# Splitting a 512-column matmul with stationary weights into two of 256 columns

## The chip, the cores and the metric

The kernel runs on one core of a Trainium2 chip. The metric is the device time of one execution in microseconds (us), as the median of several runs. TensorE (PE, with its weight loads listed apart as PEld) does the matmuls, ScalarE (ACT), VectorE (DVE) and GpSimd (POOL) do the elementwise work, and SyncE (SP) issues most transfers.

## The reference, cut to what matters

One encoder layer over 256 rows of 2048 numbers, in float32. Nearly all of the arithmetic is in six products with weight matrices that are read once from memory:

```
h = rmsnorm(x, norm_mix_pre[l])
proj = h @ w_in[l]
...
y_ssm = ssd_mixer(...) @ w_ssm_out[l]
y_attn = dsa_mixer(...) @ w_attn_out[l]
...
x = x + rmsnorm(merged @ w_mix_out[l], norm_mix_post[l])
h = rmsnorm(x, norm_ffn_pre[l])
x = x + rmsnorm(conv_ffn(h, w_up[l], conv_ffn_w[l], conv_ffn_b[l], w_down[l]), norm_ffn_post[l])
```

## The kernel before

Each product is done in a split precision. Of the activations a tile such as `h_s` holds, for every block of 128 input channels, 512 columns: 256 of a rounded high part (one for each row of the input) and then 256 of the low part, the rest. Of the weights ACT writes the high part `w_hi` (L527) and DVE the low part `w_lo` (L914). The product is the sum of high by high, high weights by low activations, and low weights by high activations; low by low is left out.

Weights arrive in pieces that the code calls halves. A ring of four slots (`c % 4`) holds their high and low parts. PE waits for `lo_done` (DVE has written the low part of this half), works through the half, and counts `half_used`, for which ACT waits before it writes the slot anew.

There are two forms of work on a half:

- `half` keeps the weights stationary and moves the activations. For each of two output banks (`t`) it takes two blocks of input channels (`k`). A matmul of `w_hi` over all 512 columns of the block writes the first 256 columns of the bank (high by high) and the last 256 (high by low) together, and a matmul of `w_lo` over the 256 high columns adds to the last 256. That is four matmuls of 512 columns and four of 256 in each half, in the order high, high, low, low for each bank. When a tile of output is complete, ACT and DVE add the two parts of the bank.
- `wide_half` keeps a 128-row block of activations stationary and moves 512 columns of weights: six matmuls of 512 columns in each half.

`half` serves most of `w_in` (its queries and B, C and x parts with `h_s`, 440 halves) and all of `w_up` (with `o_s`, 256 halves), 696 in all; `wide_half` serves the rest. The order of the work is written out by hand, in loops over groups of tiles; nothing schedules it later. Small matmuls and transposes of the state-space and attention branches stand between the halves. In the trace each matmul has one row on PE and one weight load on PEld. Lines L1507 and L1510 are the matmuls of `half`, and L1518 those of `wide_half`.

Of the kernel before, what the change touches and what calls it, by code (L numbers as in the profile page):

```python
# [31 lines left out]
P = 128  # L32
T = 256
# [90 lines left out]
def build(nc, x, norm_mix_pre, norm_mix_post, norm_ffn_pre, norm_ffn_post, w_in, b_gate, conv_xbc_w,  # L124
# [3 lines left out]
    with ctx:  # L128
# [9 lines left out]
        def place(name, shape, dt, at):  # L138
            size = 2 if dt == BF16 else 4
            for s in shape[1:]:  # L140
                size *= s
            at = (at + 31) // 32 * 32
            assert at + size <= ARENA, name
            return nc.alloc_sbuf_tensor_at(name, shape, dt, offset=base + at), at + size
# [3 lines left out]
        raw, at = place("raw", [P, 4, 4, 256], F32, RR)  # L148
        w_hi, at = place("w_hi", [P, 4, 2, 256], F32R, at)
        w_lo, at = place("w_lo", [P, 4, 2, 256], F32R, at)  # L150
        gate_bias, _ = place("gate_bias", [P, WIDE], F32, at)
        tmp, at = place("tmp", [P, 2, T], F32, at)
        par, at = place("par", [P, PAR_COLS], F32, at)
        ident, at = place("ident", [P, P], F32, at)
        ones, at = place("ones", [P, P], F32, at)
        tri, at = place("tri", [P, P], F32, at)
        eps, at = place("eps", [P, 8], F32, at)
        stat, at = place("stat", [P, 3, 16], F32, at)
        mt_b, _ = place("mt_b", [P, 2, 3 * P], F32, at)
        both, _ = place("both", [P, 2, WIDE], F32, at)  # L160
        sq, at = place("sq", [P, 2, T], F32, at)
        sq_sum, at = place("sq_sum", [P, T], F32, at)
        prob_t1, _ = place("prob_t1", [P, 3 * P], F32, at)
        rms, at = place("rms", [P, T], F32, at)
        rstd, at = place("rstd", [P, T], F32, at)
        yn, at = place("yn", [P, 2, T], F32, at)
        sum_hi, at = place("sum_hi", [P, T], F32R, at)
        sum_lo, at = place("sum_lo", [P, T], F32R, at)
# [11 lines left out]
        junk, at = place("junk", [P, 2, 2 * WIDE], F32, RY)  # L180
        mix_rows, at = place("mix_rows", [KT, P], F32, at)
        par_rows, at = place("par_rows", [P, 6, P], F32, at)
        skip2, at = place("skip2", [32, 2], F32, at)
        x_rows, at = place("x_rows", [P, 2, D], F32, RY + 32 * K)
        x_again, at = place("x_again", [P, 2, D], F32, RY)
        mix_gain, at = place("mix_gain", [P, D], F32, at)
        mix_junk, at = place("mix_junk", [P, WIDE], F32, at)
        diag2, _ = place("diag2", [P, 2, P], F32, at)
        ffn_gain, at = place("ffn_gain", [P, D], F32, RH + 16 * K)
        ffn_junk, _ = place("ffn_junk", [P, WIDE], F32, at)  # L190

        k_idx, at = place("k_idx", [P, T], F32, RY + 48 * K)
        dt_w, at = place("dt_w", [P, T], F32, at)
        dtv, at = place("dtv", [64, 9, T], F32, at)
        cs, at = place("cs", [64, T], F32, at)
        assert at <= RY + 64 * K
        small, at = place("small", [64, 4], F32, RY + 20 * K)
        q_idx, at = place("q_idx", [P, 2, 2, T], F32, at)
        rel, at = place("rel", [P, 2, 3 * P], F32, at)
        assert at <= RY + 32 * K  # L200

        k_t, at = place("k_t", [P, KVH, T], F32, RG)
        v_tok, at = place("v_tok", [P, KVH, T], F32, at)
        cs_rows, at = place("cs_rows", [P, HPG, 3 * P], F32, at)
        dw_tok, at = place("dw_tok", [P, 2, P], F32, at)
        ncs_tok, at = place("ncs_tok", [P, 2, HEADS], F32, at)
        score, at = place("score", [P, 3 * P], F32, at)
        best, at = place("best", [P, 2, 8], F32, at)
        prob, at = place("prob", [P, 2, 3 * P], F32, at)
        prob_t0, at = place("prob_t0", [P, 3 * P], F32, at)  # L210
        stats, at = place("stats", [P, 2, 8], F32, at)
        q_st, at = place("q_st", [P, 2, T], F32, at)
        k_st, at = place("k_st", [P, T], F32, at)
        v_st, at = place("v_st", [P, T], F32, at)
        dt_st, at = place("dt_st", [P, 2, HPG], F32, at)
        ncs_st, at = place("ncs_st", [P, 2, HPG], F32, at)
        assert at <= RG + 32 * K, at - RG

        xc, at = place("xc", [P, GX, T], F32, RY)
        bc, at = place("bc", [P, 2, T], F32, at)  # L220
        zs, at = place("zs", [P, GX, T], F32, at)
        yx, at = place("yx", [P, GX, T], F32, at)
        xdt, at = place("xdt", [P, 2, 4 * P], F32, at)
        cb, at = place("cb", [P, 3 * P], F32, at)
        dec, at = place("dec", [P, 2, 3 * P], F32, at)
        mt, at = place("mt", [P, 2, 3 * P], F32, at)
        upad, at = place("upad", [P, 2, T + 4], F32, at)
        cc, at = place("cc", [P, 2, T], F32, at)
        th, at = place("th", [P, 2, T], F32, at)
# [3 lines left out]
        fpad, at = place("fpad", [P, 2, 2, T + 4], F32, RH)  # L233
        fcc, at = place("fcc", [P, 2, T], F32, at)
        fg, at = place("fg", [P, T], F32, at)
        fa, at = place("fa", [P, T], F32, at)
# [3 lines left out]
        bank = [ctx.enter_context(nc.psum_tensor(f"bank{b}", [P, 512], F32)) for b in range(8)]  # L240
# [1260 lines left out]
        def _(pe):  # L1501
            def half(i, per, c, src, k0, b0, b1, start):

                pe.wait_ge(lo_done, i * per + (c + 1))
                for t, b in enumerate((b0, b1)):
                    for k in range(2):
                        pe.matmul(bank[b][:], w_hi[:, c % 4, k, P * t:P * t + P], src[:, k0 + k, :],  # L1507
                                  start=start and k == 0, stop=False, skip_group_check=True)
                    for k in range(2):
                        last = pe.matmul(bank[b][:, T:2 * T], w_lo[:, c % 4, k, P * t:P * t + P], src[:, k0 + k, 0:T],  # L1510
                                         start=False, stop=True, skip_group_check=True)
                last.then_inc(half_used, 1)

            def wide_part(c, src, kt, b, t):
# [25 lines left out]
            def mm(o, a, b, start=True):  # L1540
                return pe.matmul(o, a, b, start=start, stop=True, skip_group_check=True)  # L1541
# [32 lines left out]
            for p in range(1, 8):  # L1574
                if p >= 2:
                    pe.wait_ge(tile_out, 2 * p - 2)
                for j in range(8):
                    b = 2 * (p % 2)
                    half(0, 0, 8 * p + 8 + j, h_s, 2 * j, b, b + 1, j == 0)
                    if (p, j) == (3, 6):  # L1580
                        pe.wait_ge(dt_step, 17)
                        for s in range(2):
                            pe.transpose(misc[:, P * s:P * s + P], dt_w[:, P * s:P * s + P], ident[:])
                        for s in range(2):
                            last = pe.transpose(misc[:, T + 64 * s:T + 64 * s + 64], cs[:, P * s:P * s + P],
                                                ident[0:64, 0:64])
                        last.then_inc(misc_ready, 1)
                    if p >= 4 and j == 0:
                        pe.wait_ge(misc_read, 1 + 4 * (p - 4))
                        for t in range(2):  # L1590
                            q = q_idx[:, p % 2, t, :]
                            for c0, c1, q0 in ((0, P, 0), (P, 3 * P, P)):
                                for r in range(2):
                                    at = slice(64 * r, 64 * r + 64)
                                    last = mm(bank[IDX_BANK[2 * t + r]][:, c0:c1], q[at, q0:q0 + P],
                                              k_idx[at, 0:c1 - c0], c0 == 0)
                            last.then_inc(misc_ready, 2)
                    if (p, j) == (7, 6):
                        pe.wait_ge(par_in, 16 * PAR_LOADS)
                        pe.wait_ge(skip_rows, 1)  # L1600
                        pe.wait_ge(misc_read, 1 + IDXH)
                        for b in range(4):
                            pe.transpose(bank[6][:, P * b:P * b + P], par_rows[:, b, :], ident[:])
                        rest = PAR_ROWS - 4 * P
                        pe.transpose(bank[7][:, 0:rest], par_rows[0:rest, 4, :], ident[0:rest, 0:rest])
                        pe.transpose(bank[7][:, P:P + 32], par_rows[0:32, 5, :], ident[0:32, 0:32]).then_inc(par_mm, 1)
# [159 lines left out]
            for kt in range(4):  # L1766
                for t in range(2):
                    last = mm(bank[4 + kt][:, P * t:P * t + P], gained[:, t, P * kt:P * kt + P], diag2[:, t, :], False)
# [18 lines left out]
            for t in range(2):  # L1787
                last = mm(bank[4][:, P * t:P * t + P], ones[:], diag2[:, t, :], t == 0)
# [44 lines left out]
```

## Time and profile before

| | |
|---|---|
| time of 3 runs | median 1806.31 us (1805.87 to 1806.9) |
| span of the profiled execution, first to last instruction | 1804.8 us |
| PE busy | 1785.5 us (99% of the span) |
| PEld busy | 1518.9 us (84%) |
| DVE, ACT, POOL busy | 1311.5, 1099.8, 167.6 us |
| granted clock of TensorE, mean of the span | 0.999 |

The profiled execution has no time of its own beside its span; the median of the runs is 1.5 us above that span. Matmuls are pipelined, so the duration of one matmul in the trace contains a tail that overlaps the next ones; what a matmul costs in a stream is the distance from its start to the next start.

### The profile page before, as it was taken

The numbers are of one execution on the slowest core, as the hardware profiler recorded it, in microseconds if no ns is written. First come the engines' busy times: TensorE is split into PE (matmuls) and PEld (weight loads), VectorE is DVE, ScalarE is ACT, GpSimd is POOL, SyncE is SP. The second block draws the span as 40 slices with busy tenths as digits, with TensorE's granted clock in tenths as the row PEclk, the third lists the DMA queues.
The fourth block names the chain that finished last, engine by engine and source line by source line (L and its number), as shares of the span: only waits on it lengthen the run. The fifth ranks groups of instructions, "written<-read, shape, count | busy, mean of one in ns | idle before, by whom it ended". The sixth has DMA issues, their size and how long they took to land.

```text
span 1804.8 us, 34203 instructions
## 1 busy us (share of the span) xinstructions
PE 1785.5 (99%) x9487; PEld 1518.9 (84%) x9487; DVE 1311.5 (73%) x2444; ACT 1099.8 (61%) x2154; POOL 167.6 (9%) x233
## 2 busy tenths in 40 slices
PE   7999999999999999999999999999999999999998
PEld 6888888888888888888888888888888888888886
DVE  6766688888888788788856555555887888875555
ACT  5555566667666666667755455455766666666443
POOL 2000001110110110111100000001111111110000
PEclk9999999999999999999999999999999999999999
DMA  7756665665666665666666666876566666666664
GB/s 222 213 167 188 182 183 174 205 189 173 197 188 193 178 200 162 197 198 199 203 203 188 195 189 188 222 229 200 163 189 190 190 188 189 189 187 191 194 194 160
DMA packets 360519, 345.05 MB, mean 191 GB/s; under 512 B 29121, under 2 KB 287313, under 8 KB 359825
## 3 DMA queue, kind: packets, MB, share of 16 engines
q1 hardware_dynamic: 355120, 325.14, 60.6%
q0 software_dynamic: 5312, 19.23, 3.4%
q8 instruction: 28, 0.46, 0.1%
q14 instruction: 27, 0.21, 0.0%
q10 hardware_dynamic: 32, 0.01, 0.0%
HBM read 342.13 MB, written 2.16 MB: 191 GB/s over the span
## 4 chain that ended last, share of the span: by engine, by line
PE 98%; DVE 1%; ACT 1%; DMA 0%; issue 0%; SPq 0%; DVEq 0%; ACTq 0%
PE bank L1518 39%; PE bank L1507 36%; PE bank L1510 18%; PE bank L1541 3%; PE bank L1650 0%; DMA x_rows<-in_x 0%; PE bank L1628 0%; DVE out_t L1483 0%; PE bank L1555 0%; DVE w_lo L914 0%; PE bank L1713 0%; ACT w_hi L527 0%; PE bank L1757 0%; DVE fcc L1371 0%; ACT L833 0%
## 5 line engine op out<-in xcount | busy, mean ns | idle before, releaser
L914 DVE TENSOR_TENSOR w_lo<-raw,w_hi 128x512 fp32r<-128x512 f32 x1224 | 864.6, 714 | 435.4 <-ACT w_hi L527 424.0
L527 ACT ACTIVATE w_hi<-raw 128x512 fp32r<-128x512 f32 x1224 | 760.1, 628 | 481.3 <-PE bank L1518 272.5
L1507 PE MATMUL bank<-h_s,w_hi 128*128 128x512 f32 x1760 | 559.4, 399 | 0.0
L1510 PEld LDWEIGHTS bank<-h_s,w_lo 128*128 128x128 f32 x1760 | 330.6, 188 | 78.3
L1510 PE MATMUL bank<-h_s,w_lo 128*128 128x256 f32 x1760 | 346.3, 278 | 0.0
L1507 PE MATMUL bank<-o_s,w_hi 128*128 128x512 f32 x1024 | 322.5, 396 | 1.1 <-DVE w_lo L914 0.8
L1518 PE MATMUL bank<-w_hi,y_s 128*128 128x512 f32 x1024 | 316.7, 389 | 0.0
L1507 PEld LDWEIGHTS bank<-h_s,w_hi 128*128 128x128 f32 x1760 | 268.6, 189 | 4.2 <-issue 2.7
L1518 PE MATMUL bank<-w_hi,h_s 128*128 128x512 f32 x832 | 262.0, 391 | 0.3 <-DVE w_lo L914 0.3
L1510 PEld LDWEIGHTS bank<-o_s,w_lo 128*128 128x128 f32 x1024 | 192.4, 188 | 45.5
L1518 PEld LDWEIGHTS bank<-w_hi,y_s 128*128 128x128 f32 x1024 | 192.2, 188 | 39.8
L1510 PE MATMUL bank<-o_s,w_lo 128*128 128x256 f32 x1024 | 201.3, 278 | 0.0
L1518 PE MATMUL bank<-w_lo,y_s 128*128 128x512 f32 x512 | 199.2, 389 | 0.0
L1518 PEld LDWEIGHTS bank<-w_hi,h_s 128*128 128x128 f32 x832 | 156.5, 188 | 33.0 <-DVE w_lo L914 0.7
L1518 PE MATMUL bank<-w_lo,h_s 128*128 128x512 f32 x416 | 162.2, 390 | 0.0
L1507 PEld LDWEIGHTS bank<-o_s,w_hi 128*128 128x128 f32 x1024 | 155.9, 189 | 1.5 <-DVE w_lo L914 1.0
L1518 PEld LDWEIGHTS bank<-w_lo,y_s 128*128 128x128 f32 x512 | 96.1, 188 | 19.9
L534 ACT ACTIVATE tmp<-bank 128x256 f32<-128x256 f32 x174 | 57.3, 381 | 76.7 <-PE bank L1510 76.7
L1518 PEld LDWEIGHTS bank<-w_lo,h_s 128*128 128x128 f32 x416 | 78.3, 188 | 15.3
L511 POOL TENSOR_TENSOR fpad<-fpad,rstd 128x256 f32<-128x256 f32 x64 | 53.0, 850 | 304.9 <-DVE fpad L920 283.5
L1518 PE MATMUL bank<-w_hi,o_s 128*128 128x512 f32 x256 | 79.5, 389 | 0.0
L1103 DVE SCALAR_TENSOR_TENSOR cc<-upad,par,cc 128x256 f32<-128x256 f32 x144 | 59.0, 480 | 0.0
(225 smaller groups left out, 1242.0 us busy)
## 6 DMA issues: line engine op xcount, KB each, us to landing
raw<-in_w_in SPq DMA_DIRECT2D x576, 256.0 KB, 3.0
raw<-in_w_up SPq DMA_DIRECT2D x256, 256.0 KB, 3.2
raw<-in_w_ssm_out SPq DMA_DIRECT2D x128, 256.0 KB, 3.4
raw<-in_w_down SPq DMA_DIRECT2D x128, 256.0 KB, 3.4
raw<-in_w_attn_out SPq DMA_DIRECT2D x64, 256.0 KB, 3.5
raw<-in_w_mix_out SPq DMA_DIRECT2D x64, 256.0 KB, 3.6
cs_rows<-cs_dram POOLq DMA_DIRECT2D x16, 512.0 KB, 5.1
cs_rows<-cs_dram POOLq DMA_DIRECT2D x16, 256.0 KB, 6.3
```

The lines of the kernel that those rows point to most:

```text
L511: pool.tensor_tensor(u, u, rstd[:], ALU.mult).then_inc(u_scaled, 1)
L527: act.activation(w_hi[:, c % 4, :, :], raw[:, slot, 2 * m:2 * m + 2, :], ACT.Copy).then_inc(hi_done, 1)
L534: act.activation(tmp[:, n % 2, :], bank[b][:, 0:T], ACT.Copy).then_inc(main_out, 1)
L914: dve.tensor_tensor(w_lo[:, c % 4, :, :], raw[:, (c // 2) % 4, 2 * (c % 2):2 * (c % 2) + 2, :], w_hi[:, c % 4, :, :].bitcast(F32), ALU.sub ...
L1103: ins = dve.scalar_tensor_tensor(out=cc[:, t, :], in0=upad[:, t, n:n + T], scalar=col("xbc_w", tile[t] + n * 48), in1=cc[:, t, :], op0=ALU ...
L1507: pe.matmul(bank[b][:], w_hi[:, c % 4, k, P * t:P * t + P], src[:, k0 + k, :], start=start and k == 0, stop=False, skip_group_check=True)
L1510: last = pe.matmul(bank[b][:, T:2 * T], w_lo[:, c % 4, k, P * t:P * t + P], src[:, k0 + k, 0:T], start=False, stop=True, skip_group_check= ...
L1518: last = pe.matmul(bank[b + t][:], src[:, kt, at + P * t:at + P * t + P], w, start=kt == 0 and w is hi and at == 0, stop=True, skip_group_ ...
L1541: return pe.matmul(o, a, b, start=start, stop=True, skip_group_check=True)
```

## The change

In `half` the matmul of `w_hi` over 512 columns becomes two of 256 columns with the same weights, one over the high and one over the low activations. The matmul of `w_lo` stays at 256 columns, and now follows the two of its own block, so that the order within a bank is by block: high, high, low, then high, high, low. All three have the same stop flag; the first matmul into a bank alone has the start flag.

```
                 for t, b in enumerate((b0, b1)):
                     for k in range(2):
-                        pe.matmul(bank[b][:], w_hi[:, c % 4, k, P * t:P * t + P], src[:, k0 + k, :],
-                                  start=start and k == 0, stop=False, skip_group_check=True)
-                    for k in range(2):
-                        last = pe.matmul(bank[b][:, T:2 * T], w_lo[:, c % 4, k, P * t:P * t + P], src[:, k0 + k, 0:T],
-                                         start=False, stop=True, skip_group_check=True)
+                        hi = w_hi[:, c % 4, k, P * t:P * t + P]
+                        low = w_lo[:, c % 4, k, P * t:P * t + P]
+                        for w, at, to in ((hi, 0, 0), (hi, T, T), (low, 0, T)):
+                            last = pe.matmul(bank[b][:, to:to + T], w, src[:, k0 + k, at:at + T],
+                                             start=start and k == 0 and w is hi and at == 0, stop=True,
+                                             skip_group_check=True)
                 last.then_inc(half_used, 1)
```

On PE, at the head of the loop over the products with `w_up` (`o_s` are the activations, `bank0` and `bank1` the two output banks, the register operation works out what the next half waits for), there stand before:

```order
L1507 MATMUL bank0<-o_s_73,w_hi_50 128x512 x2
L1510 MATMUL bank0<-o_s_73,w_lo_51 128x256 x2
L1507 MATMUL bank1<-o_s_73,w_hi_50 128x512 x2
L1510 MATMUL bank1<-o_s_73,w_lo_51 128x256 x2
L1504 REGISTER_ALU
```

and now, at the same place:

```order
L1510 MATMUL bank0<-o_s_73,w_hi_50 128x256 x2
L1510 MATMUL bank0<-o_s_73,w_lo_51 128x256
L1510 MATMUL bank0<-o_s_73,w_hi_50 128x256 x2
L1510 MATMUL bank0<-o_s_73,w_lo_51 128x256
L1510 MATMUL bank1<-o_s_73,w_hi_50 128x256 x2
L1510 MATMUL bank1<-o_s_73,w_lo_51 128x256
L1510 MATMUL bank1<-o_s_73,w_hi_50 128x256 x2
L1510 MATMUL bank1<-o_s_73,w_lo_51 128x256
```

A half has 12 matmuls in place of 8, all of 256 columns, and still 3072 columns in all. The instructions of ACT, DVE and SP stand as before.

## Rows read from the trace of the kernel before

**Rows 1.** The page: busy us of each engine, share of the span, instructions.

```profile
PE 1785.5 (99%) x9487; PEld 1518.9 (84%) x9487; DVE 1311.5 (73%) x2444; ACT 1099.8 (61%) x2154; POOL 167.6 (9%) x233
```

**Rows 2.** The chain that ended last, shares of the span by line.

```profile
PE bank L1518 39%; PE bank L1507 36%; PE bank L1510 18%; PE bank L1541 3%; PE bank L1650 0%; DMA x_rows<-in_x 0%; PE bank L1628 0%; DVE out_t L1483 0%; PE bank L1555 0%; DVE w_lo L914 0%; PE bank L1713 0%; ACT w_hi L527 0%; PE bank L1757 0%; DVE fcc L1371 0%; ACT L833 0%
```

**Rows 3.** Waits of the whole span: us in total, times, longest.

```profile
DVE w_lo L914 <- ACT w_hi L527: 424.0, 653, 1.9
...
ACT w_hi L527 <- PE bank L1510: 199.6, 273, 2.5
...
PE bank L1507 <- DVE w_lo L914: 0.8, 1, 0.8
```

**Rows 4.** Groups by line: count, busy us, mean ns of one, idle before.

```profile
L1507 PE MATMUL bank<-h_s,w_hi 128*128 128x512 f32 x1760 | 559.4, 399 | 0.0
L1510 PE MATMUL bank<-h_s,w_lo 128*128 128x256 f32 x1760 | 346.3, 278 | 0.0
L1507 PE MATMUL bank<-o_s,w_hi 128*128 128x512 f32 x1024 | 322.5, 396 | 1.1 <-DVE w_lo L914 0.8
...
L1518 PEld LDWEIGHTS bank<-w_hi,y_s 128*128 128x128 f32 x1024 | 192.2, 188 | 39.8
...
L1518 PEld LDWEIGHTS bank<-w_lo,y_s 128*128 128x128 f32 x512 | 96.1, 188 | 19.9
```

**Rows 5.** Windows: one stretch of the `w_up` loop, busy us and clock.

```profile
1317.00:1327.00 10.00, 10.00 (x60) 8.76 (x59) 7.87 (x14) 6.58 (x13) 1.68 (x2) 1.00 0.69 203
```

**Rows 6.** Timeline of PE in that stretch: start us, length, instruction, count.

```profile
1317.78 0.62 PE L1507 MATMUL bank<-o_s,w_hi 128*128 128x512 f32 x2
1318.24 0.40 PE L1510 MATMUL bank<-o_s,w_lo 128*128 128x256 f32 x2
1318.47 0.63 PE L1507 MATMUL bank<-o_s,w_hi 128*128 128x512 f32 x2
1318.94 0.39 PE L1510 MATMUL bank<-o_s,w_lo 128*128 128x256 f32 x2
1319.17 0.63 PE L1507 MATMUL bank<-o_s,w_hi 128*128 128x512 f32 x2
...
1326.60 0.40 PE L1510 MATMUL bank<-o_s,w_lo 128*128 128x256 f32 x2
1326.84 0.63 PE L1507 MATMUL bank<-o_s,w_hi 128*128 128x512 f32 x2
```

**Rows 7.** Timeline, weight loads and matmuls of `half` just after a wait.

```profile
1304.40 0.30 PEld L1507 LDWEIGHTS bank<-o_s,w_hi 128*128 128x128 f32 x2 [1.02 <-DVE w_lo L914]
1304.40 0.73 PE L1507 MATMUL bank<-o_s,w_hi 128*128 128x512 f32 x2 [0.82 <-DVE w_lo L914]
1304.74 0.42 PEld L1510 LDWEIGHTS bank<-o_s,w_lo 128*128 128x128 f32 x2
```

**Rows 8.** Timeline of PE, undisturbed 512-column matmuls of `wide_half`.

```profile
1200.00 0.39 PE L1518 MATMUL bank<-w_lo,h_s 128*128 128x512 f32 x1
1200.22 0.62 PE L1518 MATMUL bank<-w_hi,h_s 128*128 128x512 f32 x2
...
1204.08 0.39 PE L1518 MATMUL bank<-w_lo,h_s 128*128 128x512 f32 x1
```

**Rows 9.** Timeline of PE, two lone 256-column matmuls among those of `wide_half`.

```profile
782.97 0.40 PE L1518 MATMUL bank<-w_hi,h_s 128*128 128x512 f32 x1
783.20 0.28 PE L1541 MATMUL bank<-sum_hi,ones 128*128 128x256 f32 x1
783.32 0.28 PE L1541 MATMUL bank<-sum_lo,ones 128*128 128x256 f32 x1
783.44 0.40 PE L1518 MATMUL bank<-w_hi,h_s 128*128 128x512 f32 x1
783.68 0.39 PE L1518 MATMUL bank<-w_lo,h_s 128*128 128x512 f32 x1
```

**Rows 10.** Timeline of PE, `wide_half` just after a wait.

```profile
732.23 0.50 PE L1518 MATMUL bank<-w_hi,h_s 128*128 128x512 f32 x1 [0.28 <-DVE w_lo L914]
732.57 0.39 PE L1518 MATMUL bank<-w_lo,h_s 128*128 128x512 f32 x1
732.80 0.63 PE L1518 MATMUL bank<-w_hi,h_s 128*128 128x512 f32 x2
733.26 0.39 PE L1518 MATMUL bank<-w_lo,h_s 128*128 128x512 f32 x1
733.49 0.63 PE L1518 MATMUL bank<-w_hi,h_s 128*128 128x512 f32 x2
```

## The prediction

> **What bounds the kernel now.** I read the page's busy times first. PE is busy in 99% of the span and has as many weight loads as matmuls, 9487 of each [rows 1]. The reader should then look at the chain that ended last: it runs along PE almost throughout, and the two lines of `half`, L1507 and L1510, hold 36% and 18% of it [rows 2]. So more than half of the time hangs on the pace of the matmuls that the change touches, and a nanosecond per matmul counts in full. The waits say the same from the other side: DVE waits for ACT and ACT waits for PE to free weight slots, 273 times at L1510, while PE waited for weights at L1507 once by this view [rows 3]. ACT, DVE and the loads follow PE.
>
> The groups by line give the counts, 1760 + 1024 = 2784 matmuls of 512 columns at L1507 and as many of 256 at L1510, which is 696 halves. Their mean durations, 396 to 399 and 278 ns [rows 4], must not be used as costs: they hold a tail that overlaps the next matmul. The pace is in the timeline, from start to start. In a stretch of the `w_up` loop where PE is busy without a break at a granted clock of 1.00, the 2.4 GHz level [rows 5], 13 groups of high, high, low, low run from 1317.78 to 1326.84, 9.06 us or 0.6969 each; a half is two such groups, 1.394 us [rows 6]. Within a group two high matmuls take 0.46 or 0.47 us and two low ones 0.23 (once 0.24). Over all 13 groups the high ones take 6.06 us and the low ones 3.00 us, so **a 512-column matmul costs 233.1 ns and a 256-column one 115.4 ns**, each with its own weight load behind the matmul before it.
>
> **The change, part by part.** It removes 4 matmuls of 512 columns from each half and adds 8 of 256. The columns stay at 3072. Per half: before 4 x 233.1 + 4 x 115.4 = 1394 ns; after 12 x 115.4 = 1385 ns. The difference is -9 ns a half, and 696 halves make **-6.4 us**. The unit is the only thing on which the sum rests, so it is worth bounding.
>
> The added weight loads are 4 in a half, 2784 in all. The same block of weights is loaded twice in a row; I take it that nothing is saved there, since in `wide_half` the matmuls with `w_hi` and `w_lo` on the same block of `y_s` follow each other and there are 1024 + 512 loads all the same [rows 4]. What covers a load is the matmul that streams meanwhile. After a wait the cover is gone and the load can be seen: two loads in a row last 0.30 us where one shows 0.19, so the second begins 0.11 us after the first [rows 7]. A load thus holds the load path for about 110 ns. Behind a 512-column matmul that is hidden twice over. Behind a 256-column one it just fits, and after the change every load stands behind a 256-column one. Before, half of them already do: the load of the second low matmul and that of the first high matmul of the next bank. The 115.4 ns were taken in exactly these places, so they include whatever the load costs there. That is why I use them without a supplement.
>
> The bounds. Below: a pair of load and matmul cannot go faster than the 110 ns of the load, so 12 x 110 = 1320 ns a half and -74 x 696 = -51 us. Above: if a 512-column matmul really costs what it does in the undisturbed wide stretch, 18 matmuls from 1200.00 to 1204.08 or 226.7 ns [rows 8], then the low ones of `half` have to account for the rest of the 1394 ns, (1394 - 907)/4 = 121.8 ns, and 12 of these make 1462 ns, +68 a half, +47 us. I take 115.4, near the middle, because it is read in the same loop, from the same tiles and with the same neighbours as the new matmuls will have. The step at which the sign changes is 1394/12 = 116.2 ns, less than 1 ns above my value; so the sign is weakly held.
>
> Order and flags: the low matmul now follows the high ones of its own block and adds to the columns that the matmul before it wrote. Before, the second low matmul did the same after the first, inside the 115.4 ns; I cost it at nothing, covered by that reading, and if that cover failed it would show as a longer step before the low matmul alone. Waits: one for `lo_done` at each half and one count of `half_used`, as before. If PE is 0.6% quicker per half, ACT and DVE have to deliver a half in 1.385 us; in the stretch read they are busy 6.58 and 7.87 us of 10 [rows 5], so they keep up. Slots are released a few ns earlier; nothing else moves on DVE, ACT or SP. If PE is slower, all three simply wait longer, and the whole of it is paid.
>
> **What a fixed cost would do.** Two 256-column matmuls take 231 ns against 233 for one of 512 [rows 6]: no cost per matmul is left over, the time goes by columns. The Trainium skill (TensorE: Matmul & The Clock Gate, section Back-to-back issue gap) says otherwise: the gap between warm matmuls is the columns at 2.4 GHz plus a fixed 2.5 ns or so. By that rule the 2784 added matmuls would cost 7 us, an estimate from that page, where the rows give -6.4 us. The trace has no sequence of 256-column matmuls alone that would settle it.
>
> **The rivals.**
>
> *A fixed cost for each pair of load and matmul (slower).* An undisturbed 512-column matmul takes 226.7 ns [rows 8]; 512 columns at 2.4 GHz are 213.3, so 13.4 ns are over. If these belong to the pair and not to the columns, a 256-column matmul takes 106.7 + 13.4 = 120.1 ns, a half 1441 ns, and the kernel becomes 47 x 696 = 33 us longer: 1839. For it: the two lone 256-column matmuls in the wide stretch take 0.24 us together [rows 9]; and 6 pairs a half at 226.7 are 1360 ns against 1394 for 8 pairs and the same columns. Against it: the low matmuls in `half` start 115.4 ns apart, not 120; and 512-column matmuls are not always at 226.7: behind a wait, with no 256-column one near, four of them take from 732.57 to 733.49, 230 each [rows 10]. So a high matmul at 233 needs no hidden cost of its low neighbour. It decides from 116.2 ns on. Its upper end is the +47 us above.
>
> *A small fixed cost (slower).* If half of the way between 115.4 and 120.1 is true, say 117.3 ns, a half takes 1408 ns: +14 x 696 = +10 us, 1816. The rounding of the timeline, 0.01 us, does not exclude it for so short a difference between two sums. The rule of the Trainium skill named above (TensorE: Matmul & The Clock Gate) is nearest to this rival.
>
> *The load bounds the pace (faster).* If equal neighbours let the loads run at their own pace, with the matmuls going along, 110 to 113 ns: at 112, 1344 ns a half, -50 x 696 = -35 us, 1772. For it: the 512-column matmuls settle at a better pace when they run undisturbed among equals, 226.7 against 230 and more [rows 8, 10], and half of 226.7 is 113.4. Against it: no 256-column group in [rows 6] is below 0.23 us.
>
> *Nothing to be seen.* If the pace goes strictly by the columns at 0.4538 ns (1394/3072), the half stays at 1394 ns and the time at 1806.3. This is the limit of my forecast, and 0.8 ns for each matmul divide the two.
>
> **How the numbers follow.** The profiled span is 1804.8 us and the median of the runs 1806.3, 1.5 us outside it that the change leaves alone. 1806.3 - 6.4 = 1799.9 us, say 1800. Chances: by columns with the rate of the low matmuls 0.45 (a quarter of it closer to no change than can be told, 0.2% being 3.6 us and about what measurement separates); bounded by the load 0.12; a small fixed cost 0.16; the full fixed cost up to its upper end 0.27. Faster by over 0.2%: 0.34 + 0.12 = 0.46. Within 0.2%: 0.11 plus 0.03 of the small fixed cost = 0.14. Slower: 0.40. The range for 8 in 10 leaves out the far part of the load-bound case and the top of the fixed cost: 1780 to 1850. The likeliest case alone spans 1792 to 1808 (114.4 to 116.4 ns).
>
> **What the profile after would show.** Groups: no 512-column matmuls from `half`, 8352 of 256 columns, 12271 matmuls and loads on the page. Timeline in the `w_up` loop: pairs of high matmuls with 0.23 us, low ones with 0.115, a half in 1.38 to 1.39 us; 1.41 or more makes the fixed cost right, 1.36 or less the load. Weight loads should start within some ns of the matmul before the one they serve. PE stays busy at a clock of 1.00, ACT and DVE still wait for PE. I would be wrong in another way if new waits of PE for `w_lo` appear, if the step before the low matmul differs from the others, or if PE shows gaps while it fetches the longer program.

## The result: slower by 1.5%

The changed kernel takes 1833.88 us (median of 4 runs, 1833.33 to 1834.28) against 1806.16 us for the kernel before (4 runs): 27.7 us more, a ratio of 1.0152 with a 95% interval of 1.0138 to 1.0167. I had forecast 1800 with a range of 1780 to 1850, so the time lies within the range, but on the other side of no change. It lies close to the rival with a fixed cost for each pair of weight load and matmul (1839).

First the page of the kernel after, with its busy row and its chain, for [rows 1, 2], and its groups by line, for [rows 4].

```profile
PE 1813.5 (99%) x12271; PEld 1672.6 (91%) x12271; DVE 1313.2 (72%) x2444; ACT 1097.4 (60%) x2154; POOL 158.3 (9%) x233
...
PE bank L1510 54%; PE bank L1519 39%; PE bank L1542 3%; PE bank L1651 0%; DMA x_rows<-in_x 0%; PE bank L1629 0%; DVE out_t L1483 0%; PE bank L1556 0%; DVE w_lo L914 0%; PE bank L1714 0%; ACT w_hi L527 0%; PE bank L1758 0%; DVE fcc L1371 0%; ACT L833 0%; DVE fa L1382 0%
...
L1510 PE MATMUL bank<-h_s,w_hi 128*128 128x256 f32 x3520 | 641.0, 284 | 0.0
...
L1510 PE MATMUL bank<-h_s,w_lo 128*128 128x256 f32 x1760 | 497.8, 283 | 0.0
L1510 PE MATMUL bank<-o_s,w_hi 128*128 128x256 f32 x2048 | 369.8, 283 | 0.7 <-DVE w_lo L914 0.4
...
L1510 PE MATMUL bank<-o_s,w_lo 128*128 128x256 f32 x1024 | 289.8, 283 | 0.0
```

The reader sees the 2784 added pairs (12271 against 9487), a chain that still runs along PE, and no new wait of PE. The matmuls of `wide_half`, now L1519, hold 39% as before.

The pace is in the windows and the timeline of PE, in the same loop as [rows 5, 6].

```profile
1330.00:1340.00 10.00, 10.00 (x86) 10.00 (x85) 7.99 (x15) 6.46 (x13) 0.74 (x2) 1.00 0.76 220
```

```profile
1335.27 0.40 PE L1510 MATMUL bank<-o_s,w_hi 128*128 128x256 f32 x2
1335.51 0.28 PE L1510 MATMUL bank<-o_s,w_lo 128*128 128x256 f32 x1
1335.63 0.40 PE L1510 MATMUL bank<-o_s,w_hi 128*128 128x256 f32 x2
1335.87 0.28 PE L1510 MATMUL bank<-o_s,w_lo 128*128 128x256 f32 x1
...
1341.39 0.40 PE L1510 MATMUL bank<-o_s,w_hi 128*128 128x256 f32 x2
```

From 1335.27 to 1341.39 there are 17 blocks of high, high, low in 6.12 us: 360 ns a block, **120.0 ns a matmul**, with no difference between high and low, at a granted clock of 1.00. A half takes 1440 ns against 1393. (From the single start times the half of before is 1393.3 ns.) That is 46.7 ns more, and 696 halves make 32.5 us.

Of these 32.5 us the line's first and last starts show a little less. This is the view of L1510, with the shortest, median and longest duration and the first and last start:

```profile
L1510 PE MATMUL bank<-h_s,w_hi x3520: 278/283/468, 37.8 to 743.5; 128*128 128x256 f32 x196
...
L1510 PE MATMUL bank<-o_s,w_hi x2048: 278/283/387, 1277.1 to 1649.3; 128*128 128x256 f32 x187
```

Before, the high matmuls stood at L1507, in the same view:

```profile
L1507 PE MATMUL bank<-h_s,w_hi x1760: 389/396/585, 38.7 to 727.2; 128*128 128x512 f32 x196
...
L1507 PE MATMUL bank<-o_s,w_hi x1024: 387/396/500, 1261.0 to 1621.8; 128*128 128x512 f32 x171
```

So the 440 halves with `h_s` became 17.2 us longer (46.7 x 440 = 20.5) and the 256 with `o_s` 11.4 us (12.0). Counted from the start times in both traces, 96 halves of before were over 40 ns longer than the pace, by waits or by small matmuls between them, 11.6 us together; after the change 85 were, 8.2 us. The same start times separate these 3.4 us: 1.2 lie in halves that stand among other halves (14 stretched before, 3 after), and 2.1 in halves beside other matmuls (82 before and after), where the extra time went from 9.6 to 7.5 us.

### The profile page after: what moved, and what is told of

Same layout as the page of the kernel before. It is cut to its first block, busy times and chain, and to the rows that moved or that the text cites. A ratio compares the mean times of both kernels' runs of the same rounds, so it can differ in the third digit from the quotient of the medians.

```text
span 1831.7 us, 39771 instructions
## 1 busy us (share of the span) xinstructions
PE 1813.5 (99%) x12271; PEld 1672.6 (91%) x12271; DVE 1313.2 (72%) x2444; ACT 1097.4 (60%) x2154; POOL 158.3 (9%) x233
## 3 DMA queue, kind: packets, MB, share of 16 engines
HBM read 342.13 MB, written 2.16 MB: 188 GB/s over the span
## 4 chain that ended last, share of the span: by engine, by line
PE 98%; DVE 1%; ACT 1%; DMA 0%; issue 0%; SPq 0%; DVEq 0%; ACTq 0%
PE bank L1510 54%; PE bank L1519 39%; PE bank L1542 3%; PE bank L1651 0%; DMA x_rows<-in_x 0%; PE bank L1629 0%; DVE out_t L1483 0%; PE bank L1556 0%; DVE w_lo L914 0%; PE bank L1714 0%; ACT w_hi L527 0%; PE bank L1758 0%; DVE fcc L1371 0%; ACT L833 0%; DVE fa L1382 0%
## 5 line engine op out<-in xcount | busy, mean ns | idle before, releaser
L1510 PE MATMUL bank<-h_s,w_hi 128*128 128x256 f32 x3520 | 641.0, 284 | 0.0
L1510 PEld LDWEIGHTS bank<-h_s,w_hi 128*128 128x128 f32 x3520 | 548.7, 192 | 3.3 <-issue 2.7
L1510 PE MATMUL bank<-h_s,w_lo 128*128 128x256 f32 x1760 | 497.8, 283 | 0.0
L1510 PE MATMUL bank<-o_s,w_hi 128*128 128x256 f32 x2048 | 369.8, 283 | 0.7 <-DVE w_lo L914 0.4
L1510 PEld LDWEIGHTS bank<-h_s,w_lo 128*128 128x128 f32 x1760 | 337.4, 192 | 0.0
L1510 PEld LDWEIGHTS bank<-o_s,w_hi 128*128 128x128 f32 x2048 | 319.4, 192 | 1.0 <-DVE w_lo L914 0.6
L1519 PE MATMUL bank<-w_hi,y_s 128*128 128x512 f32 x1024 | 316.8, 389 | 0.0
L1510 PE MATMUL bank<-o_s,w_lo 128*128 128x256 f32 x1024 | 289.8, 283 | 0.0
L1519 PE MATMUL bank<-w_hi,h_s 128*128 128x512 f32 x832 | 261.7, 391 | 0.3 <-DVE w_lo L914 0.3
L1519 PEld LDWEIGHTS bank<-w_hi,y_s 128*128 128x128 f32 x1024 | 192.2, 188 | 39.8
L1519 PE MATMUL bank<-w_lo,y_s 128*128 128x512 f32 x512 | 199.2, 389 | 0.0
L1510 PEld LDWEIGHTS bank<-o_s,w_lo 128*128 128x128 f32 x1024 | 196.5, 192 | 0.0
L1519 PEld LDWEIGHTS bank<-w_hi,h_s 128*128 128x128 f32 x832 | 156.2, 188 | 32.9 <-DVE w_lo L914 0.7
L1519 PE MATMUL bank<-w_lo,h_s 128*128 128x512 f32 x416 | 161.9, 389 | 0.0
L1519 PEld LDWEIGHTS bank<-w_lo,y_s 128*128 128x128 f32 x512 | 96.1, 188 | 19.8
L1519 PEld LDWEIGHTS bank<-w_lo,h_s 128*128 128x128 f32 x416 | 78.2, 188 | 15.3
L1519 PE MATMUL bank<-w_hi,o_s 128*128 128x512 f32 x256 | 79.4, 389 | 0.0
```

Of the source, the lines that this page charges most:

```text
L1510: last = pe.matmul(bank[b][:, to:to + T], w, src[:, k0 + k, at:at + T], start=start and k == 0 and w is hi and at == 0, stop=True, skip_gr ...
L1519: last = pe.matmul(bank[b + t][:], src[:, kt, at + P * t:at + P * t + P], w, start=kt == 0 and w is hi and at == 0, stop=True, skip_group_ ...
```

## The experiments

The theories. **FIXED**: each pair of weight load and matmul costs its columns at 2.4 GHz (one column in a cycle) plus 13.3 ns. **LOAD**: a short matmul waits for the load path, which takes 120 ns. **ORDER**: not the split but the new order, or the low matmul that adds to columns just written, costs the time. **COLUMNS**, the forecast: the time goes by columns. In e1 and e5 work is added, so their total times say nothing here. The others leave out nothing and add nothing but the pairs that their text names.

### e1: series of equal matmuls

```
             with pe.Fori(1, 16) as i:
                 up_turn(i, False)
+            def series(sizes, wide=P):
+                for m, n in enumerate(sizes):
+                    pe.matmul(bank[7][0:wide, 0:n], o_s[:, m % 16, 0:wide], o_s[:, (m + 1) % 16, 0:n],
+                              start=m == 0, stop=True, skip_group_check=True)
+            for n in (512, 448, 384, 320, 288, 256, 192, 128):
+                series([n] * 24)
+            for wide in (64, 32):
+                for n in (512, 256):
+                    series([n] * 24, wide)
+            series([512, 512, 256, 256] * 6)
+            series([512, 256] * 12)
+            series(([512] * 8 + [256] * 8) * 2)
```

> The kernel before, with series of matmuls on its own tiles put between the w_up and the w_down products (their results go to a bank that nobody reads): 24 each of 512, 448, 384, 320, 288, 256, 192 and 128 columns with weights of 128 columns, then 24 each of 512 and 256 columns with weights of 64 and of 32 columns, then mixed series. Theory FIXED (each pair of weight load and matmul costs its columns at 2.4 GHz plus 13.3 ns): steps of 226.7, 200, 173.3, 146.7, 133.3, 120 ns for 512 to 256; below that the load decides, somewhere between 93 and 120 ns. Theory LOAD (a short matmul waits for the load path, 120 ns; the excess of a long one goes by its columns, 0.4427 ns each): 226.7, 198.3, 170, 141.7, 127.5, then 120 flat for 256, 192 and 128. At 320 columns the two differ by 5 ns. If the excess belongs to the load, weights of 64 or 32 columns shrink it (220 and 216 at 512 columns); if it belongs to the matmul alone they leave 226.7 and 120. Mixed, 512, 512, 256, 256: FIXED expects 693 to 697 ns for each four although the 256-column steps read 115; in runs of eight and eight FIXED expects the steps of 256 to begin short (113 to 116) and to settle at 120, and 226.7 at the end of the runs of 512; a theory of cost by columns expects 115 throughout a run.

The timeline of PE at the fourth and the last matmul of four of the series, 512, 320, 256 and 192 columns, 20 steps apart in each, at a granted clock of 1.00. A row of two (x2) starts with the matmul meant and holds the next one as well. The last two rows are from the runs of eight and eight: the second of eight matmuls of 256 columns, and the first of 512 behind them:

```profile
1622.20 0.39 PE L1795 MATMUL bank<-o_s 128*128 128x512 f32 x1
...
1626.74 0.39 PE L1795 MATMUL bank<-o_s 128*128 128x512 f32 x1
...
1636.45 0.46 PE L1795 MATMUL bank<-o_s 128*128 128x320 f32 x2
...
1639.38 0.44 PE L1795 MATMUL bank<-o_s 128*128 128x320 f32 x2
...
1643.04 0.40 PE L1795 MATMUL bank<-o_s 128*128 128x256 f32 x2
...
1645.44 0.37 PE L1795 MATMUL bank<-o_s 128*128 128x256 f32 x2
...
1645.88 0.38 PE L1795 MATMUL bank<-o_s 128*128 128x192 f32 x2
...
1648.11 0.35 PE L1795 MATMUL bank<-o_s 128*128 128x192 f32 x2
...
1677.80 0.40 PE L1795 MATMUL bank<-o_s 128*128 128x256 f32 x2
...
1678.64 0.40 PE L1795 MATMUL bank<-o_s 128*128 128x512 f32 x1
```

Divided by 20: 227, 146.5, 120 and 111.5 ns; the last two rows are 7 steps apart, 120 ns each. The single start times, over the last 12 steps of each series, give the table; FIXED is columns at 2.4 GHz plus 13.3.

| columns | 512 | 448 | 384 | 320 | 288 | 256 | 192 | 128 |
|---|---|---|---|---|---|---|---|---|
| measured, ns a step | 226.7 | 203.0 | 173.3 | 146.7 | 131.7 | 120.0 | 111.7 | 111.7 |
| FIXED, ns | 226.7 | 200.0 | 173.3 | 146.7 | 133.3 | 120.0 | 93.3 | 66.7 |

FIXED holds within 2% from 512 down to 256 columns; between these two a column costs (226.7 - 120.0)/256 = 0.417 ns, which is a cycle at 2.4 GHz. LOAD falls: it wanted 141.7 ns at 320, and 120 at 192, where 111.7 is seen. The load's own floor is 111.7 ns, below the 120 of a 256-column matmul. COLUMNS falls at 256, where it wanted 115.

The mixed series 512, 512, 256, 256 gives the steps of the kernel before, away from DVE and ACT: 233, 236, 116, 112, 233, 231, 113, 119. In runs of eight and eight the first step of a run of 256 is 113 or 114, the next 119 or 120, and all others are 120; the steps of the 512 behind it are 233, 236, 228, 233, 230, and only then 227, 227, 226. So **115 and 233 belong to the alternation**. Within a short run the 256-column steps look 5 ns too cheap and the 512-column ones 6 ns too dear.

One expectation was missed. Weights of 64 or 32 columns bring 256-column steps down to 113.3 ns, but 512-column steps up, to 230.0 and 231.7, where a smaller load was to shrink both. So the 13.3 ns are not simply a piece of the load.

### e2 and e3: the order alone, the split alone

```
                     for k in range(2):
                         pe.matmul(bank[b][:], w_hi[...], src[:, k0 + k, :], ...)
-                    for k in range(2):
                         last = pe.matmul(bank[b][:, T:2 * T], w_lo[...], src[:, k0 + k, 0:T], ...)
```

> The order of the change without its split: in each block of channels the 512-column high matmul, then the 256-column low one (high, low, high, low in place of high, high, low, low). FIXED and LOAD: the number of pairs and their columns are those of before, so 1393 ns a half within some ns and a time within 0.3% of 1806 us. Rival ORDER (the low matmul that adds to columns just written, or the new order of weights, is what costs): 1430 ns a half or more and 1825 to 1834 us.

```
                     for k in range(2):
-                        pe.matmul(bank[b][:], w_hi[...], src[:, k0 + k, :],
-                                  start=start and k == 0, stop=False, skip_group_check=True)
+                        for at in (0, T):
+                            pe.matmul(bank[b][:, at:at + T], w_hi[...], src[:, k0 + k, at:at + T],
+                                      start=start and k == 0 and at == 0, stop=False, skip_group_check=True)
                     for k in range(2):
                         last = pe.matmul(bank[b][:, T:2 * T], w_lo[...], src[:, k0 + k, 0:T], ...)
```

> The split of the change without its order: each high matmul is two of 256 columns, the low ones still follow at the end of the bank, and the stop flags stand on the low ones only. FIXED and LOAD: 12 steps of 120 ns, 1440 ns a half, 1834 us as the whole change. ORDER: 1806 us.

The split alone takes 1833.88 us, ratio 1.0152 (1.0136 to 1.0167), to the last digit the median of the whole change; its half is 1440 ns. So the split is the cause, and the order and the flags add nothing to it. In the timeline of e3, in the `w_up` loop, 18 steps (four high, two low for each bank) take 2.16 us, 120.0 ns each:

```profile
1335.23 0.40 PE L1511 MATMUL bank<-o_s,w_lo 128*128 128x256 f32 x2
1335.47 0.64 PE L1508 MATMUL bank<-o_s,w_hi 128*128 128x256 f32 x4
...
1337.39 0.40 PE L1511 MATMUL bank<-o_s,w_lo 128*128 128x256 f32 x2
```

The order alone takes 1813.2 us, ratio 1.0036 (1.0022 to 1.005): slower, a little beyond the 0.3% that I had expected at most, but by 7 us, where ORDER wanted 19 to 28. The timeline of e2 has two rhythms, one in the loop over groups and one in the `w_up` loop:

```profile
240.66 0.39 PE L1507 MATMUL bank<-h_s,w_hi 128*128 128x512 f32 x1
240.89 0.28 PE L1509 MATMUL bank<-h_s,w_lo 128*128 128x256 f32 x1
...
245.86 0.39 PE L1507 MATMUL bank<-h_s,w_hi 128*128 128x512 f32 x1
...
1400.13 0.40 PE L1507 MATMUL bank<-o_s,w_hi 128*128 128x512 f32 x1
1400.36 0.28 PE L1509 MATMUL bank<-o_s,w_lo 128*128 128x256 f32 x1
...
1403.66 0.40 PE L1507 MATMUL bank<-o_s,w_hi 128*128 128x512 f32 x1
```

In the first, 15 pairs of high and low take 5.20 us, 346.7 ns each, which is exactly 226.7 + 120.0 although the steps are 230 and 117. In the second, 10 take 3.53 us, 353 each. About a fifth of the halves run in the first rhythm (1387 ns a half) and most others in the second (1409 to 1421). The first appears behind some of the interruptions by small matmuls and lasts until the next; what selects it stays open.

### e4: longer runs

```
                         pe.matmul(bank[b][:], w_hi[...], src[:, k0 + k, :], ...)
+                for t, b in enumerate((b0, b1)):
                     for k in range(2):
                         last = pe.matmul(bank[b][:, T:2 * T], w_lo[...], src[:, k0 + k, 0:T], ...)
```

> Before, with the four high matmuls of a half first (both banks) and then its four low ones. 8 pairs and 3072 columns as before. FIXED: 1280 + 8 x 13.3 = 1387 ns a half plus what the changes between lengths cost; the half of before has four changes and 1393 ns, this one two, so 1390 ns and 1804 us, hardly to be told from 1806; the 256-column steps begin at 113 to 116 and rise to 120 by the fourth, and the 512-column ones fall from 232 to 227. A cost by columns expects 115 and 233 throughout.

It takes 1810.88 us, ratio 1.0026 (1.0016 to 1.0036): slightly slower, where I had expected 2 us less. The steps are as expected in kind, on average 234, 234, 232, 228 and then 117, 120, 119, 119 ns, but their sum is 1403 ns, not 1390. In the `w_up` loop:

```profile
1401.03 1.09 PE L1507 MATMUL bank<-o_s,w_hi 128*128 128x512 f32 x4
1401.96 0.64 PE L1511 MATMUL bank<-o_s,w_lo 128*128 128x256 f32 x4
1402.43 1.09 PE L1507 MATMUL bank<-o_s,w_hi 128*128 128x512 f32 x4
```

So the loss from changes between lengths is not a fixed price for each change; on top of the 1387 ns of FIXED a half has shown between 0 (the first rhythm of e2) and 34 ns (the slowest of its second).

### e5: what the fixed part does not hang on

```
+            def series(n, wide=P, banks=(7,), add=True, weights=16, halves=(0,), plain=False):
+                of = [o_s[:, m, :].bitcast(F32) if plain else o_s[:, m, :] for m in range(16)]
+                for m in range(24):
+                    at, to = halves[m % len(halves)], halves[m % len(halves)]
+                    pe.matmul(bank[banks[m % len(banks)]][0:wide, to:to + n], of[m % weights][:, 0:wide],
+                              of[(m + 1) % 16][:, at:at + n],
+                              start=not add or m < len(banks), stop=True, skip_group_check=True)
+            series(512)
+            series(512, banks=(6, 7))
+            series(512, add=False)
+            series(512, weights=1)
...
```

> The kernel before with further series of 24 equal matmuls at the same place, one condition changed in each: 512 and 256 columns into one bank, into two banks in turn, without adding to the bank (each starts anew), with one and the same block of weights throughout; 256 columns into the two ends of the bank in turn; 256 columns with weights of 96 columns, 384 with 64 and with 96, 256 with one block of 64; 256 and 128 columns in plain float32. FIXED as a cost of the pair alone: 226.7 at 512 and 120 at 256 in all series with weights of 128 columns. If adding to the same bank is what costs 13.3 ns, two banks or no adding bring 216 and 109; if a change of weights is what costs, one block throughout does. If the load is what costs, 256 with weights of 96 columns lies between 113.3 (64 columns, measured) and 120.

The timeline, at the fourth and the last matmul of the series with one block of weights, 512 and then 256 columns (20 steps each), and of plain float32 with 256 columns (40 rows):

```profile
1639.52 0.39 PE L1797 MATMUL bank<-o_s 128*128 128x512 f32 x1
...
1644.06 0.39 PE L1797 MATMUL bank<-o_s 128*128 128x512 f32 x1
...
1653.28 0.40 PE L1797 MATMUL bank<-o_s 128*128 128x256 f32 x2
...
1655.68 0.40 PE L1797 MATMUL bank<-o_s 128*128 128x256 f32 x2
...
1673.16 0.38 PE L1797 MATMUL bank<-o_s 128*128 128x256 f32 x1
...
1681.79 0.38 PE L1797 MATMUL bank<-o_s 128*128 128x256 f32 x1
```

By the single start times all four series of 512 columns settle at 226.7 ns, and those of 256 columns at 120.0: one bank or two in turn, adding or starting anew, one block of weights throughout or a new one each time, one end of the bank or both in turn. So it is neither the bank, nor the adding, nor a change of the weights: a block that is loaded again costs as much as a new one. With weights of 96 columns the 256-column steps average 116, between 113.3 and 120 as the load would have it; but 384 columns take 173.3 with weights of 64 as of 96. The tiles of the products hold rounded float32 (fp32r in the views). Plain float32 takes two rows for a matmul, 215.8 ns each at 256 columns, and there only 2.5 ns stand above 512 columns' worth of clock.

### e6, e7, e8: the split in w_up alone, in three proportions

```
-                        pe.matmul(bank[b][:], w_hi[...], src[:, k0 + k, :], start=start and k == 0, ...)
+                        for at, n in ((0, T), (T, T)) if src is o_s else ((0, 2 * T),):
+                            pe.matmul(bank[b][:, at:at + n], w_hi[...], src[:, k0 + k, at:at + n],
+                                      start=start and k == 0 and at == 0, ...)
```

In e7 the first piece has 320 columns and the second 192, in e8 384 and 128.

> The split of the high matmuls in the w_up product alone, 256 of the 696 halves; the rest as before. FIXED: 46.7 ns a half more where PE does not wait, so 256 x 46.7 = 11.9 us, of which the whole change showed 11.2 in that stretch: 1817 to 1818 us. If the slowdown came with the longer program or with the shorter lead of PE's queue in the loop over groups, this kernel would stay at 1806 to 1808.

> As the split in the w_up product alone, but into 320 and 192 columns. The same number of pairs and columns as with 256 and 256 (1818 us). FIXED with the floor that the load sets in the series (111.5 ns for 192 columns and below): 146.7 + 111.5 + 120 for each block of channels, a half 1513 ns or 120 more than before, 256 x 120 = 31 us: 1837 us, give or take what the changes of length cost. A cost by the number of pairs alone, without the floor, expects 1818 us; a cost by columns alone 1806.

> The same into 384 and 128 columns. FIXED with the load's floor: 173.3 + 111.5 + 120 = 405 ns a block, a half 1620 ns or 226 more than before, 256 x 226 = 58 us: 1864 us. Pairs alone: 1818 us. Columns alone: 1806 us.

| kernel | pieces | expected by FIXED with the floor | measured | ratio, 95% interval |
|---|---|---|---|---|
| e6 | 256 + 256 | 1817 to 1818 us | 1817.78 us | 1.0062 (1.0048 to 1.0076) |
| e7 | 320 + 192 | 1837 us | 1834.22 us | 1.0154 (1.0137 to 1.0171) |
| e8 | 384 + 128 | 1864 us | 1864.66 us | 1.0323 (1.0306 to 1.034) |

The timeline of e8 in the `w_up` loop (a row of four holds the end of one bank's high matmuls in two lengths):

```profile
1400.37 0.69 PE L1508 MATMUL bank<-o_s,w_hi 128*128 128x384 f32 x4
1400.89 0.45 PE L1511 MATMUL bank<-o_s,w_lo 128*128 128x256 f32 x2
1401.18 0.69 PE L1508 MATMUL bank<-o_s,w_hi 128*128 128x384 f32 x4
1401.70 0.45 PE L1511 MATMUL bank<-o_s,w_lo 128*128 128x256 f32 x2
1401.99 0.69 PE L1508 MATMUL bank<-o_s,w_hi 128*128 128x384 f32 x4
```

A bank takes 0.81 us, a half 1627 ns by the single start times (1620 forecast). e6 shows that the loss goes with the number of split halves: 11.5 us for 256 of them, with the loop over groups untouched, so a longer program or a shorter lead in that loop is not the cause. e7 and e8 have the pairs and columns of e6 and lose 28 and 58 us, because a piece of 192 or 128 columns costs the 111.7 ns of its load, not its columns. These two were forecast from the series alone; e7 came out 2.8 us below its forecast, e8 0.7 us above. No version beat the kernel before.

## Why the prediction was wrong

*The bound.* Right: PE bounds the kernel, every nanosecond a matmul counted, and ACT, DVE and the loads followed. ACT's waits for PE at L1510 grew from 199.6 [rows 3] to 233.6 us, and PE got no new ones.

```profile
ACT w_hi L527 <- PE bank L1510: 233.6, 324, 2.5
```


*The sum.* The step that failed is "**a 512-column matmul costs 233.1 ns and a 256-column one 115.4 ns**", and the reason given for it, that 115.4 was read "with the same neighbours as the new matmuls will have". It was not: its neighbours were 512-column matmuls. Each distance from start to start was read correctly, but in an alternation the distances are not the prices of the single matmuls. In e1, 256 columns of `o_s` show 112 to 120 in the alternation and 120.0 among equals, and 512 columns show 230 to 236 and 226.7. The sentence that no cost per matmul is left over, since two of 256 take 231 against 233 for one of 512, fails with it: among equals it is 240.0 against 226.7. With 120.0 for 115.4 the sum is 1440 - 1393 = 47 ns a half and +32.5 us in place of -6.4.

*The upper bound.* The working that splits the 1394 ns by the undisturbed 226.7 of [rows 8] gave 121.8 for the low matmul, and I set it down as the far end. It was the better reading: it uses a price taken among equals, and misses by 1.8 ns only because the alternation costs 6.7 ns a half of its own.

*The rivals.* The full fixed cost was right in mechanism and in size (120.1 forecast, 120.0 measured). Its 33 us became 27.7: the stretched halves gave back 3.4 us, and the rest, 1 to 2 us, fell away outside the halves, 0.9 of it before the first one, which starts at 37.8 in place of 38.7. The argument held against it, 512-column matmuls at 230 behind a wait [rows 10], is true of the row but proves nothing: in e1 such steps end after five matmuls behind a run of 256 columns, and the stretch of [rows 10] itself, read on, had the answer. From 733.96 on it runs at 226.7, nine matmuls in 2.04 us:

```profile
733.96 0.39 PE L1518 MATMUL bank<-w_lo,h_s 128*128 128x512 f32 x1
...
736.00 0.39 PE L1518 MATMUL bank<-w_lo,h_s 128*128 128x512 f32 x1
```

The small fixed cost (117.3) and the load as the bound (112) are excluded by the uniform 120.0. (Half of the way between 115.4 and 120.1 is 117.8, not 117.3; that rival should have read about 1819, not 1816.) The fixed 2.5 ns that the Trainium skill (TensorE: Matmul & The Clock Gate, section Back-to-back issue gap) gives for an isolated gap had the sign right, which the rows had seemed to deny; for this stream of loads and matmuls the runs here show 13.3, and 2.5 only in the plain float32 rows of e5.

*Covers and chances.* No saving from the repeated weights, as said; e5 shows it. The added loads do not set the pace alone: their floor of 111.7 is below 120, though PEld shows 10.00 busy us of 10 in the window of the kernel after, against 8.76 before [rows 5]. That they are wholly covered is not shown: weights of 64 columns make a 256-column step 6.7 ns shorter. The order and flags cost nothing in the split form, as said. The range held because it was drawn wide enough to take in this rival, not because the sum was near; the chance of 0.40 for slower was too low for a sign that hung on 0.8 ns taken from a mixture.

## What to carry to other kernels

The distance between two starts prices a matmul only in a run of its equals. In a mixture take the sum over the whole pattern, and check it against a uniform stretch elsewhere in the trace before dividing it among lengths. In a kernel bound by PE, cutting a matmul in two costs 13.3 ns among equals for the added pair of load and matmul in this format (11.7 here, 46.7 for four cuts, since the split also ended the alternation), and more once a piece falls below the 111.7 ns of its load: so count pairs, not only columns.

## What was not expected of the hardware

After a change of length or a wait, 512-column steps take 228 to 236 ns for up to six matmuls before they settle at 226.7. Alternating single matmuls of 512 and 256 columns run in one of two rhythms, 346.7 or about 353 ns a pair, for long stretches, with the same instructions. With weights of 64 columns 256-column steps fall to 113.3 ns while 512-column steps rise to 230. What the 13.3 ns consist of stays open: they depend neither on the bank, nor on adding, nor on new weights, and on the width of the weights at 256 columns but not at 384. In all these runs each matmul has a load of its own, so none tells a price of the matmul from a price of its load.
